# Attention with both heads of a pair worked on in turn, block by block

**Profiler page.** How to read it: one execution, slowest core, us unless ns; L and a number is a source line. 1 busy time by engine, 2 the same in 40 slices (tenths; PEclk the granted TensorE clock), 3 DMA queues, 4 the chain that set the end, 5 groups by cost and what they waited for, 6 DMA issues and landing times.

```text
span 2269.2 us, 40209 instructions; the slowest of 8 cores (2246.3 to 2269.2 us)
## 1 busy us (share of the span) xinstructions
PE 2145.3 (95%) x10866; PEld 1009.4 (44%) x10866; DVE 1090.9 (48%) x1704; ACT 704.6 (31%) x1182; POOL 178.7 (8%) x234
## 2 busy tenths in 40 slices
PE   5999889899989999999999999989999999999997
PEld 2454444444444444444444544443444444444443
DVE  1225556544474545555232356674446645554543
ACT  1446445222232221313024455542221413222130
POOL 1000000000000110202020000000000002010011
PEclk9999999899999999999999999989999999999999
DMA  9426544664144353548731121344212435444352
GB/s 141 66 38 88 103 85 105 132 158 82 32 160 148 140 195 130 195 133 218 188 85 33 23 47 30 54 111 154 36 29 84 150 130 186 165 153 175 133 202 93
DMA packets 61473, 261.61 MB, mean 115 GB/s; under 512 B 8050, under 2 KB 19314, under 8 KB 41084
## 3 DMA queue, kind: packets, MB, share of 16 engines
q1 hardware_dynamic: 34084, 194.54, 25.1%
q0 software_dynamic: 27168, 64.49, 18.1%
HBM read 306.43 MB, written 35.91 MB: 151 GB/s over the span
## 4 chain that ended last, share of the span: by engine, by line
PE 85%; DMA 7%; DVE 4%; issue 2%; ACT 1%; POOL 0%; DVEq 0%; POOLq 0%; ACTq 0%; SPq 0%
PE bank L329 78%; PE bank L327 6%; DMA pool<-wup_s 2%; DMA pool<-rden_s 2%; DMA pool<-xt 1%; ACT pool L318 1%; DMA pool<-wdn_s 1%; DMA pool<-dft 1%; PE bank L954 1%; DVE pool L1128 1%; DVE pool L647 0%; DVE pool L892 0%; DVE pool L974 0%; DVE pool L838 0%; DVE pool L937 0%
## 5 line engine op out<-in xcount | busy, mean ns | idle before, releaser
L329 PE MATMUL bank<-pool 128*128 128x512 bf16 (+1 forms) x8892 | 1980.0, 379 | 61.9 <-DMA pool<-xt 22.8
L329 PEld LDWEIGHTS bank<-pool 128*128 128x128 bf16 x8892 | 860.6, 100 | 1069.4 <-issue 160.0
L318 ACT ACTIVATE pool<-bank 128x512 bf16<-128x512 f32 (+7 forms) x290 | 166.7, 581 | 379.9 <-PE bank L329 187.2
L327 PE MATMUL bank<-pool 128*65 128x192 bf16 (+8 forms) x1718 | 222.9, 247 | 38.9 <-DVE pool L647 28.4
L1068 DVE TENSOR_SCALAR pool<-bank,pool 128x512 f32<-128x512 f32 x256 | 187.9, 748 | 145.5 <-PE bank L329 130.1
L1072 ACT ACTIVATE pool<-pool 128x512 bf16<-128x512 f32 x256 | 160.4, 628 | 284.8 <-DVE pool L1068 202.0
L647 DVE TENSOR_TENSOR pool<-pool 128x448 bf16<-128x448 bf16 (+1 forms) x320 | 129.1, 409 | 202.3 <-ACT pool L637 200.7
L637 ACT ACTIVATE pool<-bank 128x448 bf16<-128x448 f32 (+1 forms) x320 | 177.1, 568 | 90.5 <-PE bank L327 80.4
L327 PEld LDWEIGHTS bank<-pool 128*65 128x65 bf16 (+2 forms) x1718 | 134.2, 105 | 159.0 <-issue 95.0
L1009 ACT ACTIVATE pool<-bank 128x512 bf16<-128x512 f32 x128 | 76.2, 597 | 260.5 <-PE bank L329 257.6
L1017 DVE TENSOR_TENSOR pool<-bank,pool 128x512 f32<-128x512 f32 x64 | 44.2, 691 | 171.7 <-PE bank L329 167.1
(11 more groups left out here) (45 smaller groups left out, 568.8 us busy)
## 6 DMA issues: line engine op xcount, KB each, us to landing
pool<-wup_s SPq DMA_DIRECT2D x64, 1024.0 KB, 5.8
pool<-wdn_s SPq DMA_DIRECT2D x64, 1024.0 KB, 6.0
pool<-x SPq DMA_DIRECT2D x32, 512.0 KB, 3.8
out<-pool SPq DMA_DIRECT2D x32, 512.0 KB, 6.6
pool<-wqk POOLq DMA_DIRECT2D x24, 512.0 KB, 7.0
wup_s<-wup POOLq DMA_DIRECT2D x8, 1024.0 KB, 13.7
pool<-rden_s SPq DMA_DIRECT2D x8, 1024.0 KB, 12.5
wdn_s<-wdn POOLq DMA_DIRECT2D x8, 1024.0 KB, 10.9
```

Of the source, the lines that this page charges most:

```text
L318: return kb.op("act", lambda e: e.activation(out=out, in_=in_, func=AF.Copy), reads, writes)
L327: return kb.op("pe", lambda e: e.matmul(out, lhsT, rhs, start=start, stop=stop, skip_group_check=True), reads, writes)
L329: return kb.op("pe", lambda e: e.matmul(out, lhsT, rhs, start=start, stop=stop), reads, writes)
```

**Old kernel.**

| | before |
|---|---|
| median of 3 runs | 2547.42 us |
| lowest, highest run | 2269.79, 2582.76 us |
| profiled execution, its own time | 2270.78 us |
| its span on the slowest core | 2269.2 us |
| spans of all cores | 2246.3 to 2269.2 us |
| TensorE busy | 2145.3 us (95%) |
| VectorE busy | 1090.9 us (48%) |
| ScalarE busy | 704.6 us (31%) |

**Task.**

```python
DILATED_GROUPS = ((128, 1), (512, 4), (2048, 16))   # window, dilation
q, k, v = heads(x @ w_in)                           # 24 heads of 64
for g, (window, d) in enumerate(DILATED_GROUPS):
    R = window // (2 * d)                           # 64
    logits = q_i . k_(i + m d) * 64**-0.5 + bias_table[bucket(m d)]   for |m| <= R
    out_g, lse_g = softmax(logits) @ v, logsumexp(logits)
attn = sum_g softmax_g(lse) * out_g                 # 8 heads of 64
merged = gate_a * (attn @ w_attn_out) + gate_f * (real(fft2(u)) @ w_fourier_out)
h = layer_norm(ALPHA * x + merged @ w_out)
out = layer_norm(ALPHA * h + relu(h @ w_up + b_up)**2 @ w_down + b_down)
```

**Change tried.** The blocks of the two heads alternate. The score products of a block are issued for both heads at a time, product by product in turn, every second step, two steps ahead. The output products of one head go to a single open bank; those of the next 512 queries wait in a queue until that bank is complete. The exponentials have five buffers in place of three. Where few banks are free, drains that are put off are issued first. Names: `items` are the steps, `late` the put-off drains, `pend` the merges.

```diff
@@ -451,6 +451,8 @@
             def v_chunk_steps(g, d, nkc, c, eng):
                 seg, kc = c // nkc, c % nkc
                 t0 = (128 * kc) * d + seg
+                if len(bank_free) < 2:
+                    run_late()
                 bk, br = next_bank()
                 for dc in range(8):
                     if d == 1:
@@ -526,7 +530,10 @@
             acc0, acc0_r = place(s, "acc0", F32, [2, S], 149248, parts=65, nres=2)
             acc1_r = []
             acc1 = None
-            PT, PT_r = place(s, "PT", BF16, [3, 512], 79872, nres=3)
+            PTa, PTa_r = place(s, "PT", BF16, [3, 512], 79872, nres=3)
+            PTb, PTb_r = place(s, "PT2", BF16, [2, 512], 198528, nres=2)
+            PTs = [PTa[:, 0], PTa[:, 1], PTa[:, 2], PTb[:, 0], PTb[:, 1]]
+            PT_r = PTa_r + PTb_r
             rbc, rbc_r = place(s, "rbc", F32, [2, S], 165632, parts=64)
             rd, rd_r = place(s, "rd", F32, [32], 182016)
             if s > 0:
@@ -616,9 +623,9 @@
                             visits.append((c, seg * L + qa, qb - qa, j0, bank_i, bcol))
                         nb = visits[-1][4] + 1
                         sbanks = {}
-                        otile = {}
 
                         def emit_qk(bi):
+                            run_late()
                             bk, br = next_bank()
                             sbanks[bi] = (bk, br)
                             first = True
@@ -628,74 +635,98 @@
                                 mm(bk[:, bcol:bcol + w], kT[:, c * 128:(c + 1) * 128], qT[:, q0:q0 + w],
                                    first, False, qkres, [br], skip=True)
                                 first = False
+                                yield
 
                         def emit_exp(bi, pb):
                             bk, br = sbanks.pop(bi)
                             vs = [v for v in visits if v[4] == bi]
                             c0 = min(v[5] for v in vs)
                             c1 = max(v[5] + v[2] for v in vs)
-                            kb.op("act", lambda e: e.activation(out=PT[:, pb, c0:c1], in_=bk[:, c0:c1], func=AF.Exp),
+                            kb.op("act", lambda e: e.activation(out=PTs[pb][:, c0:c1], in_=bk[:, c0:c1], func=AF.Exp),
                                   [br], [PT_r[pb]])
                             bfree(br)
...
 
+                        pieces = []
+                        total = [0] * 4
+                        for (c, q0, w, j0, bank_i, bcol) in visits:
+                            pos = q0
+                            while pos < q0 + w:
+                                ot = pos // 512
+                                end = min(q0 + w, (ot + 1) * 512)
+                                pieces.append((bank_i, c, ot, pos, end, bcol + pos - q0))
+                                total[ot] += 1
+                                pos = end
+                        queue = []
+                        cur = [0, 0, None]
+
                         def emit_pv(bi, pb, pend):
-                            vs = [v for v in visits if v[4] == bi]
-                            for (c, q0, w, j0, bank_i, bcol) in vs:
-                                pos = q0
-                                while pos < q0 + w:
-                                    ot = pos // 512
-                                    end = min(q0 + w, (ot + 1) * 512)
-                                    if ot not in otile:
-                                        otile[ot] = next_bank() + (True,)
-                                    ob, obr, first = otile[ot]
-                                    otile[ot] = (ob, obr, False)
+                            for pc in pieces:
+                                if pc[0] == bi:
+                                    queue.append(pc + (pb,))
+                            while cur[0] < 4:
+                                ot = cur[0]
+                                ready = [pc for pc in queue if pc[2] == ot]
+                                if not ready:
+                                    break
+                                for pc in ready:
+                                    queue.remove(pc)
+                                    (b_, c, o_, pos, end, pcol, pb_) = pc
+                                    if cur[2] is None:
+                                        if not bank_free:
+                                            run_late()
+                                        cur[2] = next_bank()
+                                    ob, obr = cur[2]
                                     mm(ob[0:65, pos - ot * 512:end - ot * 512], V[:, g, c, hg, :],
-                                       PT[:, pb, bcol + pos - q0:bcol + end - q0],
-                                       first, False, [V_r[g], PT_r[pb]], [obr], skip=True)
-                                    pos = end
...
-                                assert not otile
+                                       PTs[pb_][:, pcol:pcol + end - pos],
+                                       cur[1] == 0, False, [V_r[g], PT_r[pb_]], [obr], skip=True)
+                                    cur[1] += 1
+                                if cur[1] < total[ot]:
+                                    break
+                                ob, obr = cur[2]
+
+                                def merge(ot=ot, ob=ob, obr=obr):
...
+                                    bfree(obr)
+
+                                pend.append(merge)
+                                cur[0] += 1
+                                cur[1], cur[2] = 0, None
 
                         return nb, emit_qk, emit_exp, emit_pv
 
                     heads = [make_head(0), make_head(1)]
-                    items = [(hd, bi) for hd in heads for bi in range(hd[0])]
-                    LA = 2
-                    for it in items[:LA]:
-                        it[0][1](it[1])
+                    items = [(hd, bi) for bi in range(heads[0][0]) for hd in heads]
+
+                    def qk_pair(ii):
+                        gens = [it[0][1](it[1]) for it in items[ii:ii + 2]]
+                        while gens:
+                            for gn in list(gens):
+                                if next(gn, 0) == 0:
+                                    gens.remove(gn)
+
+                    qk_pair(0)
                     dense = dense_for(pair_i)
                     per = NDENSE[pair_i] // len(items)
...
@@ -706,7 +737,7 @@
                     pend = []
                     last = None
                     for ii, it in enumerate(items):
-                        pb = pt_cnt[0] % 3
+                        pb = pt_cnt[0] % 5
                         pt_cnt[0] += 1
                         it[0][2](it[1], pb)
...
-                        if ii + LA < len(items):
-                            nx = items[ii + LA]
-                            nx[0][1](nx[1])
+                        if ii % 2 == 0 and ii + 2 < len(items):
+                            qk_pair(ii + 2)
...
-            mem.free("wqk", "tab", "PT", "V", "qk", "acc0")
+            mem.free("wqk", "tab", "PT", "PT2", "V", "qk", "acc0")
```

More of the change, by code:

```diff
@@ L640, in emit_exp @@
                             if d == 16:
-                                pv = PT[:, pb, :].rearrange("p (a b) -> p a b", a=4)
+                                pv = PTs[pb].rearrange("p (a b) -> p a b", a=4)
                                 tcols = tab[:, ts, 128 * e2:128 * e2 + 128].unsqueeze(1).to_broadcast(
@@ L644, in emit_exp @@
                             else:
-                                pv = PT[:, pb, c0:c1]
+                                pv = PTs[pb][:, c0:c1]
                                 tcols = tab[:, ts, 512 * e2 + c0:512 * e2 + c1]
@@ L648, in emit_exp @@
                                   [PT_r[pb], tab_r[ts]], [PT_r[pb]])
-                        def emit_pv(bi, pb, pend):
-                            vs = [v for v in visits if v[4] == bi]
-                            for (c, q0, w, j0, bank_i, bcol) in vs:
-                                pos = q0
-                                while pos < q0 + w:
-                                    ot = pos // 512
-                                    end = min(q0 + w, (ot + 1) * 512)
-                                    if ot not in otile:
-                                        otile[ot] = next_bank() + (True,)
-                                    ob, obr, first = otile[ot]
-                                    otile[ot] = (ob, obr, False)
-                                    mm(ob[0:65, pos - ot * 512:end - ot * 512], V[:, g, c, hg, :],
-                                       PT[:, pb, bcol + pos - q0:bcol + end - q0],
-                                       first, False, [V_r[g], PT_r[pb]], [obr], skip=True)
-                                    pos = end
[L665 to L689, removed]
-                                assert not otile
@@ new lines, in make_head @@
+                        queue = []
+                        cur = [0, 0, None]
```

(24 more changed lines are left out.)

**After the run.** The kernel now needs 1.8% less time.

The changed kernel takes 2229.46 us (median of 6 runs, 2221.89 to 2328.17) against 2272.97 us of the kernel before, measured beside it; the ratio is 0.982, with a 95% interval of 0.9802 to 0.9838, which is 41 us less. Runs in which one die's cores had a lower clock are left out of every ratio, and of every time from here on (without them the two medians are 2228.9 and 2269.9 us); the first table's 2547.42 us of before was such a run.

A forecast was written before the change was run, and what follows sets the result against it. TensorE was taken to set the time in the attention stages. Some 50 us at most from overlapping score products, less a third for waits, left about 35 us: from 2270 to 2235 us, range 2205 to 2272.

The forecast's parts named there:

- TensorE is the engine that sets the time: Attention stages: TensorE carries 85% of the chain that ended last; a shorter stream there shortens the end almost one for one.
- The second head's block costs nearly nothing.: Score products: if products on partitions 0-63 and 64-127 run at the same time, the second head's block is almost free.
- Some 50 us at most: Score products: most that overlap could save, 41 us for 128 double blocks plus 10 us for 32 of 128-column products.
- Without overlap only the change between forms is spared: Score products: if the halves don't overlap, about 0.11 us a double block, 17 us in all, ending at 2253 us or thereabouts.
- A third is given back through waits.: Matmuls waiting for banks and multiplications: a third taken off the some 50 us, leaving about 35 us.
- scarce banks and back-to-back merges: Waits: three score banks beside two output banks, and both heads' VectorE merges (0.69 to 1.08 us each) ahead of a multiplication.

**Why the prediction was right.**

The measured outcome is 41 us less, a ratio of 0.982, and its main cause is that score products of the two heads, on partitions 0-63 and 64-127, run on TensorE at the same time once they stand in one run. With both heads' products in the same joint, alternating run but on the same 64 rows the kernel took 2248.0 us instead of 2228.9, and four 256-column products took 540 ns instead of 325. That overlap is 19 of the 41 us. Another 18 us come from the joint run itself, which spares changes between 64-row and 128-row matmuls; the rest is within the noise.

- *"TensorE is the engine that sets the time", so a shorter stream there shortens the end almost one for one.* Right. Over the four cores read by single matmuls, the score products hold TensorE 43 us less and the output products, with the waits behind them, 7 us less; the mean span of these four cores fell by 50.0 us (2258.9 to 2208.9), that of all eight by 42.8 us (2259.0 to 2216.2).
- *The second head's block costs nearly nothing.* Right: two blocks of two products take 325 ns, one took 321. The Trainium skill, "TensorE: Matmul & The Clock Gate", Part 3: Packing small matmuls — row/col tiling, says that matmuls on different row groups run together, starting about 4 ns apart; the 3 ns of this trace agree.
- *Some 50 us at most, from 160 double blocks at 0.32 and 0.3 us.* The size was a little high: 43.4 us of score products. The kernel before already issued the first two or more blocks of each pair of heads in one run, where a 256-column product costs 109 ns from start to start, not 160; and blocks with a 192-column product take 0.29 us.
- *Without overlap only the change between forms is spared, 0.11 us a double block, 17 us in all.* The size came out, in part by luck. On the same rows the score products take 85.5 us against 94.1 with one head's block in each step, and the output products 100.2 against 108.2, together 16.6 us; the mean span of the eight cores over the runs of each kernel fell by about as much (2253.9 to 2237.4), the median time by 18 us (2266.1 to 2248.0), with an uncertainty of about ten. The prediction priced the change behind a block alone: after the last 256-column product of a block the next 128-row matmul starts 201 ns later, while the next product of the same form starts 109 ns later, 92 ns for the change. There is one ahead of it too: after a 256-column output product (128 rows) a score product starts 205 ns later, another 128-row matmul 109 ns later, 96 ns more. The runs of score products fell by 134 (270 to 136), not 160. By both prices that would be 25 us; in the same traces the time at the lower clock level (1.2 GHz) rose from 71 to 87 us a core, and how much of the difference that explains isn't shown. The Trainium skill, "TensorEngine Tiling (Array Packing)", Key Properties, says that a change of tiling mode drains the engine; it gives no price.
- *A third is given back through waits.* The size was right, the place only in part. TensorE's idle time, mean of the eight cores, rises from 102.7 to 116.6 us, 14 us where 15 were taken off. That the time came out at 2229 us and not at 2235 lies in the other term: TensorE was busy 57 us less (2140.0 to 2082.9), not 50. Of the 14 us, 12 are waiting for the bias multiplication (23.9 to 35.9) and 4 waiting for ScalarE's copies out of a bank ahead of a short matmul (7.7 to 12.0). The prediction blamed scarce banks and back-to-back merges. The largest single waits come from VectorE, which works in order, standing for the transfer of the reciprocals, up to 11 us at once: the time in which TensorE is idle during such a stand rises from 7.7 to 14.4 us, about half of the give-back. With those multiplications three steps later it fell to 6.5 us, yet the kernel took 2228.3 us, no less that the runs can tell: 3 us of other waits came in its place, and the granted clock was 0.979 instead of 0.983. What the other half waits for stays open.
- *The order of the steps and the larger buffers* were given no price. Right: with both, but one head's block in each step, the kernel took 2266.1 us, ratio 1.0002.

The account is then: with a joint run alone 18 us (2266.1 to 2248.0 us), with the overlap 19 us more (2248.0 to 2228.9). The overlap is worth 31 us of TensorE's time (85.5 to 54.6 us of score products) and loses 10 of them to more idle time (106.8 to 116.6 us).

**What to carry to other kernels.**

Where a matmul uses half the rows, look for its partner on the other half and put both in one run: the partner was free here, and a run of its own costs some 96 ns ahead of it and 92 ns behind it for the changes of form. The partners need not alternate within a run of this size. Expect part of the gain to come back as waits: here 14 us of 57, about half of it while VectorE stood for a transfer. Taking one such wait away need not help, and the granted clock is to be read again afterwards: here it fell with the wait.

**What the runs showed of the hardware.**

In these traces matmuls on different halves of the rows do not keep the program's order of starts; which is which is told by their widths. With the first head's products (192, 256 columns) ahead of the second's (192, 256), the second head's first product started 7 ns after the first head's, before the first head's second product at 93 ns, and the whole run took 301 ns against 298 with alternation; in runs of four 128-column products from each head it took 340 ns against 330. The Trainium skill, "TensorE: Matmul & The Clock Gate", Part 3: Packing small matmuls — row/col tiling, says that matmuls start and end strictly in program order. These starts and the run's length differ from that, and the measurement decides: in strict order the second head's first product could not have started before 93 ns.
